# Twelve pre-cast experts, one transfer per expert, query weights loaded late, query row norm two tiles ahead

## The edit

Twelve experts of layer one are cast ahead into HBM. The three weight tensors of an expert lie side by side in one fp32 tensor, and a cast or a gather of an expert is one transfer of 128 rows. The query weights are no longer cast into HBM: GpSimd casts them straight into SBUF after it has issued the last scatter of layer one. ScalarE's and VectorE's orders in the query stage run two tiles ahead, TensorE turns the next tile after one large block instead of three, and in the projection of layer one ScalarE norms the second half of the next tile before it copies the logits. The casts beside the projection are paced by TensorE's progress.

```diff
-CVT = ([5 + (27 * i + 13) // 9 for i in range(9)], ...)
+CVT = ([5 + (27 * i + 13) // 12 for i in range(12)], ...)
...
             if i > 0:
                 turn_out(i - 1)
-                logits_out(i - 1)
             if l == 0 and i + 1 < len(tiles):
                 norm_out(i + 1, (1,))
+            if i > 0:
+                logits_out(i - 1)
...
 # TensorE, query stage
-            for b in (1, 2, 3):
-                block(i, b)
+            block(i, 1)
             if i + 1 < 10:
                 qturn(i + 1)
-            block(i, 4)
+            for b in (2, 3, 4):
+                block(i, b)
...
 # ScalarE, query stage
+        row_std(('q', 1), TILES0[1][1])
         hbq_out(0)
         qturn_out(0)
         for i in range(10):
+            if i + 1 < 10:
+                hbq_out(i + 1)
             if i > 0:
                 qout_out(i - 1)
             evac(i, 0)
+            if i >= 2:
+                evac(i, 1)
+            if i + 1 < 10:
+                qturn_out(i + 1)
+            if i + 2 < 10:
+                row_std(('q', i + 2), TILES0[i + 2][1])
+            if i >= 2:
+                evac(i, 2)
+                evac(i, 3)
+                evac(i, 4)
...
 # VectorE: sums, statistics, centring and scaling of tile i + 2 (before: i + 1)
...
 # GpSimd, one expert
-            for c in range(3):
-                dst = WEX[l][s][:, c * 4096:(c + 1) * 4096]
-                if SOURCE[l][i] == 'cast':
-                    pool.dma_start(out=dst, in_=third(l, e, c)).then_inc(d_wp[s], 16)
+            if SOURCE[l][i] == 'cast':
+                pool.dma_start(out=WEX[l][s][:, :], in_=expert(l, e)).then_inc(d_wp[s], 16)
...
 # GpSimd, beside the convolution (j) and the projection (i)
             if j >= 2:
                 keep(0, *todo.pop(0))
-                if j % 3 == 2 and j > 2:
-                    keep(0, *todo.pop(0))
-            for q in range(4):
-                if j == 3 + 3 * q:
-                    (a quarter of wout)
-        for i in range(NT[0]):
-            if todo:
+            if 4 <= j < 12:
+                (an eighth of wout)
+            elif j >= 2:
                 keep(0, *todo.pop(0))
-            keep_q(i)
+        for i in range(1, NT[0] - 1):
+            for q in (0, 2):
+                pool.wait_ge(p_proj.sem, p_proj.at[0, i, q])
+                keep(0, *todo.pop(0))
         prefetch(0)
         experts(0)
+        pool.wait_ge(p_y.sem, p_y.at[0, NE[0] - 1, 3])
+        pool.dma_start(out=wkv[:]..., in_=wkv_d[:, :]).then_inc(d_wkv, 16)
+        for q in range(4):
+            pool.dma_start(out=wqr[q][:]..., in_=wq_d[:, 8192 * q:8192 * (q + 1)]).then_inc(r_wq.sem(q), 16)
...
 # SyncE, last five experts
-        sp.wait_ge(p_y.sem, p_y.at[0, last, 3])
-        sp.dma_start(out=wkv[:]..., in_=wbq[:, 0:8192]).then_inc(d_wkv, 16)
-        sp.wait_ge(p_y.sem, p_y.at[0, last + 1, 3])
-        load_wq(2)
-        sp.wait_ge(p_y.sem, p_y.at[0, last + 2, 3])
-        load_wq(3)
...
-        load_wq(0)
-        load_wq(1)
```

More of the change, by code:

```diff
@@ L40 @@
 AHEAD = 5
-CVT = ([5 + (27 * i + 13) // 9 for i in range(9)], [5 + (27 * i + 13) // 8 for i in range(8)])
+CVT = ([5 + (27 * i + 13) // 12 for i in range(12)], [5 + (27 * i + 13) // 8 for i in range(8)])
 NY = 4
-CONV_CASTS = 18
 XTILES = [(0, 128), (128, 176)] + [(176 + 128 * k, 304 + 128 * k) for k in range(8)]
@@ L123, in build @@
     wout_d = din("wout", [128, NJ * D])
[L124 to L127, removed]
+    wex_d = din("wexp", [2 * NEXP * 128, 12288])
     wr_d = din("wr", [2, 128, NJ * 36])
@@ L140, in build @@
     wbf = [dtmp(f"wbf{i}", [len(CVT[i]) * 128, 12288], BF16) for i in range(2)]
-    wbq = dtmp("wbq", [128, NJ * 2560], BF16)
     bdr = dtmp("bdr", [3, NBIAS], BF16)
@@ L259, in build @@
         for name, shape, dt in (
-                ("gate", [128, nti], F32), ("itok", [128, nti], U32), ("idst", [128, nti], U32), ("widx", [128, 3, nov], U32),
+                ("gate", [128, nti], F32), ("itok", [128, nti], U32), ("idst", [128, nti], U32), ("widx", [128, nov], U32),
                 ("fd", [128, nti], F32), ("ft", [128, nti], F32), ("END", None, None), ("gk", [128, 2, nt], F32), ("gmax", [128, nt], F32), ("gd", [128, nt, 4], F32), ("gexp", [128, nt, 4], F32),
@@ L359, in by_phase, with expert @@
         return rows.rearrange("(t f) d -> f t d", f=4)
[L361 to L364, removed]
+    def expert(l, e):
+        return wex_d[(l * NEXP + e) * 128:(l * NEXP + e + 1) * 128, :]
     sem = nc.alloc_semaphore
@@ L392, in build @@
             s = i % NSLOT
-            h, n = (d_ws[s], 16) if SOURCE[l][i] == 'kept' else (d_wp[s], 48)
+            h, n = (d_ws[s], 16) if SOURCE[l][i] == 'kept' else (d_wp[s], 16)
             got[h] = got.get(h, 0) + n
             weights_in[l, i] = (h, got[h])
[L398 to L403, removed]
+    cast_no = {k: n for n, k in enumerate((l, k, c) for l in range(2) for k in range(len(CVT[l])) for c in range(3))}
     JG = [(j, g) for j in range(NJ) for g in range(4)]
@@ L602, in logits_rows @@
                 pe.transpose(PS[7][0:n, 0:36], lgt[l][row_no[l, i] % 2][:, 0:n], ident[0:36, 0:36]).then_inc(p_row.sem, 1)
-            pe.wait_ge(d_wpr[l], 64)
+            pe.wait_ge(d_wpr[l], (128, 64)[l])
             pe.wait_ge((d_bsp0, d_bsp1)[l], 16)
@@ L1319, in route @@
             dve.wait_ge(vc.sem, vc.up())
-            for h in range(2):
-                dve.tensor_scalar(out=r["widx"][:, h, :], in0=wrow[:], scalar1=2.0, scalar2=float(h), op0=ALU.mult, op1=ALU.add)
-            dve.tensor_copy(out=r["widx"][:, 2, :], in_=wrow[:]).then_inc(v_rt.sem, 1)
+            dve.tensor_copy(out=r["widx"][:], in_=wrow[:]).then_inc(v_rt.sem, 1)
             dve.wait_ge(p_rt.sem, p_rt.at[l, 'tab'])
@@ L1405, in vector_program @@
         dve.wait_ge(d_gam, 64)
[L1406 to L1411, removed]
-        for i in range(10):
[L1413 to L1421, removed]
+        for i in range(2):
+            n, r = TILES0[i][1], cqh[i]
+            sum_a(i)
+            sum_b(i)
+            row_stats(('q', i), r, n)
+            row_centre(('q', i), r, n, gamq)
+            row_scale(('q', i), r, n, betq)
+        for i in range(10):
+            ahead = i + 2 < 10
+            r2 = cqh[i % 2]
+            n2 = TILES0[i + 2][1] if ahead else 0
+            if i < 2:
+                take(i, 0)
+                rope(i, 4)
+            if ahead:
+                sum_a(i + 2)
+                sum_b(i + 2)
+            if i >= 2:
+                take(i, 0)
+            if ahead:
+                row_stats(('q', i + 2), r2, n2)
             if i >= 2:
                 take(i, 1)
-            if more:
-                row_centre(('q', i + 1), r1, n1, gamq)
+            if ahead:
+                row_centre(('q', i + 2), r2, n2, gamq)
             if i >= 2:
                 take(i, 2)
-            if more:
-                row_scale(('q', i + 1), r1, n1, betq)
+            if ahead:
+                row_scale(('q', i + 2), r2, n2, betq)
             if i >= 2:
@@ L1432, in vector_program @@
                 take(i, 4)
-            rope(i, 4 if i < 2 else 36)
+                rope(i, 36)
         dve.wait_ge(p_blk.sem, p_blk.end)
@@ L1506, in gpsimd_program @@
         for n in sorted({ROWS[l] - 1 for l in range(2)} | {2 * ROWS[l] - 1 for l in range(2)} |
-                        {2 * NEXP * 256 - 1, 2 * NEXP * 128 - 1}):
+                        {2 * NEXP * 128 - 1}):
             reg = pool.alloc_register(f"bnd{n}")
@@ L1517, in load_x, with keep @@
             pool.dma_start(out=xs[i % 3][0:b - a, :], in_=by_phase(xe_d[a:b, :])).then_inc(r_xs.sem(i), 16)
[L1519 to L1529, removed]
+        def keep(l, k, c, deep=2):
+            n = cast_no[l, k, c]
+            if n >= deep:
+                pool.wait_ge(*r_cv.of(n - deep))
+            pool.dma_start(out=wbf[l][k * 128:(k + 1) * 128, c * 4096:(c + 1) * 4096], in_=expert(l, CVT[l][k])[:, c * 4096:(c + 1) * 4096]).then_inc(r_cv.sem(n), 16)
         def load_expert(l, i):
@@ L1539, in load_expert @@
                 pool.wait_ge(v_rt.sem, v_rt.at[l, 'widx'])
-            for c in range(3):
-                dst = WEX[l][s][:, c * 4096:(c + 1) * 4096]
-                if SOURCE[l][i] == 'cast':
-                    pool.dma_start(out=dst, in_=third(l, e, c)).then_inc(d_wp[s], 16)
[L1544 to L1547, removed]
+            if SOURCE[l][i] == 'cast':
+                pool.dma_start(out=WEX[l][s][:, :], in_=expert(l, e)).then_inc(d_wp[s], 16)
+            else:
+                pool.indirect_dma_start(out=WEX[l][s][:, :], out_offset=None, in_=wex_d[:, :], in_offset=bass.IndirectOffsetOnAxis(ap=R[l]["widx"][:, e:e + 1], axis=0),
+                                        bounds_check=limits[2 * NEXP * 128 - 1], oob_is_err=False).then_inc(d_wp[s], 16)
         def prefetch(l):
@@ L1612, in gpsimd_program @@
                 load_w(j + 1)
+            if j == 4:
+                pool.wait_ge(p_xT.sem, p_xT.end)
```

(47 more changed lines are left out.)

## The computation

```python
for layer in range(2):
    if layer == 0:
        mix = conformer_conv(h, ...)      # @w_in, GLU, width-31 conv, norm, silu, @w_out
    else:
        q = rope_partial((h @ w_q + b_q).reshape(B, L, 32, 64), pos)
        mix = swa_with_sinks(q, k_sh, v_sh, sinks) @ w_o + b_o
    h = layer_norm(ALPHA * h + mix, ...)
    # flat: the top 2 of 8 experts inside the best of 4 groups
    # hid = silu(x @ w1[e]) * (x @ w3[e]) * gate;   ffn = sum over e of hid @ w2[e]
    h = layer_norm(ALPHA * h + hier_moe(h, ...), ...)
    if layer == 0:
        k_sh = rope_partial(h @ w_k + b_k);  v_sh = h @ w_v + b_v
```

## The kernel as it stood

| | |
|---|---|
| median of three | 2804.98 us (2800.63 to 2887.27) |
| profiled execution | 2782.53 us, span 2781.4 us |
| TensorE matmul busy | 1803.1 us (65%) |
| VectorE, ScalarE, GpSimd busy | 1094.8, 913.6, 439.3 us |
| chain that ended last | TensorE 43%, DMA 29% (20% of the span on expert weights) |
| DMA moved | 503.20 MB, mean 181 GB/s |
| granted TensorE clock, mean | 0.817 of full |

### One profiled run, no edit

The page is one execution under the profiler, slowest core; times in us unless marked ns, Lnnn a source line. Parts: engine busy times, 40 slices in busy tenths (PEclk is TensorE's granted clock), DMA queues, the critical chain, the costliest instruction groups (busy, mean ns, idle before and its releaser), DMA issues.

```text
span 2781.4 us, 40653 instructions; the slowest of 8 cores (2729.6 to 2781.4 us)
## 1 busy us (share of the span) xinstructions
PE 1803.1 (65%) x15825; PEld 1229.1 (44%) x15825; DVE 1094.8 (39%) x1580; ACT 913.6 (33%) x1288; POOL 439.3 (16%) x541
## 2 busy tenths in 40 slices
PE   1999996888653366656626897779944656466510
PEld 1777673344343355545512333335543545354410
DVE  0666552655441122222235563545451122122259
ACT  1588776445211122222212334532211222122200
POOL 1000000000031233332200000000022232333200
PEclk8999997999776688888967997569967788788865
DMA  8399999996599999999964758779579999999967
GB/s 118 52 137 138 139 137 148 152 158 176 119 193 196 208 219 209 214 210 212 245 241 171 214 151 130 126 131 201 180 145 189 225 202 210 205 208 201 211 244 269
DMA packets 103564, 503.20 MB, mean 181 GB/s; under 512 B 44025, under 2 KB 44153, under 8 KB 52450
## 3 DMA queue, kind: packets, MB, share of 16 engines
q0 software_dynamic: 79984, 311.42, 65.4%
q1 hardware_dynamic: 23394, 189.18, 20.1%
HBM read 906.09 MB, written 209.43 MB: 401 GB/s over the span
## 4 chain that ended last, share of the span: by engine, by line
PE 43%; DMA 29%; another core or an unknown queue 8%; DVE 7%; issue 6%; ACT 6%; POOL 1%; DVEq 0%; ACTq 0%; SPq 0%; POOLq 0%
DMA wex<-w 20%; PE ps L625 10%; PE ps L683 7%; PE ps L724 6%; PE ps L545 4%; PE ps L547 4%; DMA wsl<-win 3%; PE ps L694 3%; DMA xg<-hrow,g_itok 2%; DMA xs<-xe 2%; PE ps L594 2%; PE ps L526 2%; ACT z L892 1%; PE ps L585 1%
## 5 line engine op out<-in xcount | busy, mean ns | idle before, releaser
L683 PE MATMUL ps<-xT,wex 128*128 128x128 bf16 x6208 | 426.7, 238 | 402.9 <-DMA wex<-w 363.9
L683 PEld LDWEIGHTS ps<-xT,wex 128*128 128x128 bf16 x6208 | 416.2, 108 | 438.8 <-issue 426.4
L1351 DVE TENSOR_TENSOR hid<-ps,sa 128x256 bf16<-128x256 f32 x97 | 41.2, 425 | 836.4 <-ACT sa L958 799.1
L958 ACT ACTIVATE sa<-ps 128x256 f32<-128x256 f32 x97 | 37.2, 383 | 814.1 <-PE ps L683 716.3
L694 PE MATMUL ps<-wex,hid 128*128 128x512 bf16 x776 | 193.6, 394 | 95.3 <-DVE hid L1351 80.8
L855 ACT ACTIVATE z<-ps,cf_sb 32x300 bf16<-32x300 f32 x256 | 236.0, 922 | 32.9 <-PE ps L526 30.4
L1593 POOL DMA_INDIRECT ysc<-y,g_idst x97 | 99.0, 1021 | 793.8 <-DVE y L1359 763.7
L1098 DVE SCALAR_TENSOR_TENSOR Y<-ps,cf_sb,fs 32x300 bf16<-32x300 f32 x256 | 134.8, 527 | 132.1 <-ACT fs L869 128.9
L1359 DVE TENSOR_SCALAR y<-ps,g_gate 128x512 f32<-128x512 f32 x194 | 144.2, 749 | 73.8 <-PE ps L694 64.4
L625 PE MATMUL ps<-wout,z 128*128 128x512 bf16 (+1 forms) x640 | 163.4, 414 | 0.0
L965 ACT ACTIVATE y<-ps,g_gate 128x512 f32<-128x512 f32 x194 | 131.3, 687 | 63.1 <-PE ps L694 59.4
(11 more groups left out here) (213 smaller groups left out, 2535.4 us busy)
## 6 DMA issues: line engine op xcount, KB each, us to landing
wex<-w POOLq DMA_DIRECT2D x141, 1024.0 KB
wbf<-w POOLq DMA_DIRECT2D x51, 1024.0 KB, 22.2
wex<-wbf SPq DMA_DIRECT2D x17, 3072.0 KB, 21.4
hres<-rt SPq DMA_DIRECT2D x17, 1024.0 KB, 14.0
wsl<-win POOLq DMA_DIRECT2D x16, 1024.0 KB, 19.0
rt<-xe SPq DMA_DIRECT2D x9, 1024.0 KB, 21.4
cq_h<-hres SPq DMA_DIRECT2D x9, 1024.0 KB, 9.0
cq_ya<-ysc SPq DMA_DIRECT2D x9, 1024.0 KB, 7.2
```

The costliest lines, as they stand in the source:

```text
L683: m = pe.matmul(PH_[:, c:c + 128], lhsT=w13[:, kc, c:c + 128], rhs=xt[:, kc, :], start=(kc == 0), stop=(kc == NJ - 1))
```

## Timing with the edit

Run time went down by 1.1%.

The changed kernel takes 2773.62 us (median of 20 executions) against 2799.64 us for the kernel before (20 executions): a ratio of 0.9893, with a 95% interval of 0.9878 to 0.9909. Some executions of every kernel are slower, with the cores of one die at a lower granted clock; the medians are over all executions, the ratios over the others alone. The forecast was 2730 us.

What follows compares the result with a forecast made beforehand. Two stretches were taken to wait for the weight stream, two for short chains across engines. Terms of -27 - 25 - 28 - 24 + 12 + 5 gave -87 us, taken as -75: 2730 us, range 2680 to 2785.

Steps and rivals of the forecast that it cites:

- Three more experts read as bf16: Layer one's expert stage: 12 instead of 9 experts come back as bf16, about 27 us less.
- The query weights leave the tail of the expert stage: End of layer one's expert stage: 10.5 MB of query weights no longer read there, 25 us less.
- ScalarE's order in the projection: Layer one's projection: ScalarE normalizes the next tile before copying logits, removing most of TensorE's wait for z, 28 us less.
- The single 3 MB transfer: Expert weight transfers: one transfer per expert frees GpSimd, which isn't on the chain, 0 us.
- The query stage two tiles ahead: Query stage: the bf16 copy and its handovers move off the chain, about 3 us in eight tiles, 24 us less.
- The late query weights: Behind the last scatter: query weights cast there need 61 us, about 85 with row loads; 12 us charged for lateness.
- the way to the other side: Query weights, competing with row loads and other cores, land 60 us late; expert-stage stream gives back half; about 2815 us.
- Two more casts beside the convolution: Convolution: two more casts run beside its own weights, 5 us more.

## Afterwards

### Why the prediction missed: traffic was moved between full stretches

The sign was right (faster), the size was not: 87 us of gain were summed and 75 forecast, and the measured gain is 26 us, from 2799.64 to 2773.62 us. The main cause is that each moved transfer was priced by its own bytes and by the time at which its data are needed, and not by the loads and stores that it holds up where it lands. The largest case is the cast of the query weights behind the last expert: by it the way from the last expert to the first large query block grew from 83.6 to 123.9 us, about 40 us, where 12 were charged. Moving the query weights alone made the kernel slower (2819.89 against 2806.43 us), while the new orders of the engines, with every transfer as before, already made a ratio of 0.99 (2779.02 against 2806.43 us), and the whole change makes 0.9893. Of 52 us counted in the expert stage 35.0 came, of 28 in the projection 3.1, of 24 in the large query blocks 18.6; and 33.7 us instead of 12 were paid behind the last expert.

Between these two, new orders alone and the whole change, the transfers gave 42 us in the expert stage (588.0 to 546.2 us) and took 40 us behind the last expert and 9 us in the projection (291.5 to 300.8 us). The times of stretches are medians of the eight cores, each from one execution; stages that nothing had touched moved by 6 to 7 us between two kernels, and the 42 us hold some of that.

Step by step:

- **Three more experts read as bf16: right in kind.** I forecast 27 us less in the expert stage. Changing nine experts to twelve in the changed kernel gave 34.4 us (580.6 to 546.2 us).
- **The query weights leave the tail of the expert stage: wrong.** I took a wait of 44.75 us for an expert's weights as caused by the query reads beside it, and counted 25 us. With the query weights moved alone, the stage became 4.0 us shorter (581.2 to 577.2 us), which is within its scatter, and its last long wait for weights was still 41.65 us. The reads were beside that wait, not its cause.
- **ScalarE's order in the projection: right mechanism, but transfers took it back.** I counted 28 us; the projection became 3.1 us shorter (303.9 to 300.8 us). TensorE's wait for ScalarE's normed rows (z) between the tiles went as forecast, and with only seven casts beside the projection the way from the first tile to the tenth took 196.5 us instead of 236.6, more than counted. With the sixteen casts of the changed kernel it took 219.6 us: 1 MB stores of normed rows took 34 to 37 us each, with the DMA engines 0.97 to 1.00 busy, and TensorE waited for the rows behind them. What failed is that the casts there were put at nothing because they had cost nothing before. The kernel before had nineteen of them, with a store of 36.4 us among its ten, and a tile still came every 27.2 us on its slowest core; without ten of them its projection took 303.5 us, the same. A tile of 21.7 us, as the new order makes it, has no such slack.
- **The single 3 MB transfer: forecast at 0, as GpSimd isn't on the chain; it very likely cost about 16 us there.** GpSimd's busy time fell from 439.3 to 324.4 us, as forecast. But just ahead of the last row store of the projection three experts' weights are requested. In the four kernels with one transfer per expert that store landed after 44.1 us or more, on every core, and VectorE, which the index matmuls need, waited 14.1 to 27.8 us for it. In the three kernels with three transfers per expert it landed after 17.5 to 22.0 us, and nobody waited. This is why the part behind the tenth tile's start grew from 67.3 to 80.7 us, also with seven casts (80.5 us). The kernel with seven casts had none of them in flight at that time. The single transfer wasn't tried by itself, and what about it holds the store up (the size, the longer rows, or that GpSimd requests all three sooner) is open. In the experts of layer two it may give a little: 576.9 to 579.5 us in the four kernels, 583.9 to 592.3 us in the three.
- **The query stage two tiles ahead: right in kind, 24 us forecast.** The large blocks took 174.7 us instead of 193.3, 18.6 less.
- **The late query weights: a charge of 12 us where the way to the first large block grew by 34 (90.2 to 123.9 us), and by 40 against the new orders alone.** I asked when the weights would land and compared that with the start of the first large block. They did land in time: 71.4 us after issue, 44 us before that block. What was late were the plain loads beside them: the norm's bias took 38.56 us instead of 8.59, and the next tile's expert outputs 25.00 us. I had named that competition as the way to the other side, but with the weights as what comes late. (The 2815 us given for it don't come out of its own terms: half the gain in the expert stage and 60 us for the weights make about 2792.) Nor was it the place in the order: with the first tile's rows loaded ahead of the cast, the first large block came 120.2 us after the last expert instead of 123.9, and the time stayed the same (2772.46 us). As an inference from these runs, the stretch is paid by all the bytes that land in it.
- **Two more casts beside the convolution: 5 us charged.** The projection started 7.5 us later, but 7.4 us later also with the transfers as before, so no run shows a cost of these two.

The late cast has its reason all the same. With twelve experts and the query weights cast beside the projection as before, the way to the first large block was 32.7 us shorter, but the projection took 367.0 us, 66.2 more than in the changed kernel, and the kernel 2813.57 us in its profiled execution. Each kernel pays for the casts somewhere; beside the casts of twelve experts, the late place is the cheaper.

The Trainium skill, page "DMA: Bandwidth & Descriptors", in "Queues, rings and completion order", says that a DMA engine goes round the queues that have work for it, a packet at a time. By that rule a plain load shares the engines with a large cast, whichever engine issued it. The traces agree that they share, with 8.59 us for the bias load without the cast and 38.56 and 39.28 us with it, and don't show the order of the packets.

What stays open is whether the three further experts gave more than the 27 us that the mean rates of the two queues gave: 34.4 us were measured, and the difference is of the size by which that stage moves by itself. The casts of the changed kernel are also held back to TensorE's pace, so that they end later in the projection than before (the DMA engines 0.41 busy at 480 to 520 us and 0.96 at 680 to 720, against 1.01 and 0.19 before); what that pacing costs or gives was not tried by itself.

### What to carry to other kernels

When a transfer is moved, read the DMA share of the stretch that it goes to, and price the move by whose loads and stores land there, not only by when the moved data are needed. A stretch that looks bound by compute may hold just enough slack for slow stores; shorten it and the stores set its pace, so a saving of compute and the traffic of the same stretch don't add up. Merging transfers changes what stands in front of a small store even where the bytes stay the same. A transfer beside a long wait for another is not its cause until one of the two has been taken away.

### What the runs showed of the hardware

The price of a cast depends on what else the stretch has to do. From 7 to 16 casts of 1.05 MB the projection of the changed kernel grew by 24.2 us, 2.7 us each; from 16 to 26 by 66.2 us, 6.6 us each. With 26, the DMA engines stood at a share of 0.99 to 1.02 from 520 to 800 us. With seven, they stood at 0.36 to 0.65 in the four stretches from 520 to 680 us and TensorE was busy for 37 to 39 of 40 us. The number of casts alone doesn't set the price: the kernel before took 303.9 us there with nineteen and, without the ten of the query weights, 303.5 us with nine.

A 0.5 MB store landed after 17.5 to 22.0 us beside casts of three experts' weights in transfers of 1 MB, and after 44.1 to 47.7 us beside the same bytes in transfers of 3 MB.

TensorE's granted clock in these stretches: in the projection it reads 1.00, its level of 2.4 GHz, where TensorE is busy for 39 of 40 us, and 0.79, a mean of both levels, in the stretch of the changed kernel where it is busy for 24.51 us. So a projection starved of rows also loses clock. In the 100 us behind the last expert of the changed kernel TensorE had no work from 1380 to 1460 us, and from 1400 on the clock stood at 0.50, the level of 1.2 GHz, for 60 us.
